# Pool products as three passes of rounded halves, with the split on ScalarE and VectorE

### What is the reference?

```python
POOL_WINDOWS = (2, 4, 8, 16)          # one window for each group of 128 channels

def _pool_mix(u, hist, pos0, w_pool, pool_scale):
    ...
    for g, w in enumerate(POOL_WINDOWS):
        s = cs[:, P + 1:P + 1 + L, sl] - cs[:, P + 1 - w:P + 1 - w + L, sl]
        cnt = jnp.minimum(pos + 1, w).astype(jnp.float32)
        outs.append(s / cnt[None, :, None])
    d = (jnp.concatenate(outs, axis=-1) - u.astype(jnp.float32)).reshape(B, L, N_POOL_GROUPS, POOL_GROUP)
    z = jnp.einsum('blgc,gcd->blgd', d, w_pool.astype(jnp.float32)).reshape(B, L, D_POOL)
    return (z * pool_scale.astype(jnp.float32)).astype(u.dtype)
...
    mixed = jnp.concatenate([o_attn * jax.nn.silu(g_attn), o_pool * jax.nn.silu(g_pool)], axis=-1)
    y = mixed @ w_out
```

### Which lines change?

Each group's difference is split into a high half, a copy rounded to fp32r on ScalarE, and a low half, the rest, by a subtraction on VectorE. The halves lie in the buffers `sA` and `sB`; the low half overwrites the difference. The pool weights are split likewise, once, after the first query unit. A pool product becomes three fp32r matmuls: the first two want the high half, the third the low half. In each engine's order the split of group s stands ahead of the eviction of the next group's first unit ("u", chunk 0), and for the last group ahead of the eviction of its second gate unit. The first product of the third group in the order moves one projection unit later. The small tiles of the modulation now share memory with the high halves of the pool weights, and the load of the gate rows waits for the last unit, no longer for the last difference.

```diff
--- before.py
+++ after.py
@@ -86,7 +86,9 @@
     for s, g in enumerate(GROUPS):
         for c in range(NCH):
             units.append(("u", g, c))
-            if s and c == 0:
+            if s in (1, 2) and c == 0:
+                units.append(("z", GROUPS[s - 1], 0))
+            if s == 3 and c == 1:
                 units.append(("z", GROUPS[s - 1], 0))
             if s and c == (2 if s == 2 else 1):
                 units += [("z", GROUPS[s - 1], 1), ("z", GROUPS[s - 1], 2)]
@@ -142,6 +144,9 @@
 TRANSPOSED_IN = {PLACES[8 * j // 3 + 2]: j for j in range(PAIRS - 1)}
 TRANSPOSED_IN[NU + 1] = PAIRS - 1
 T_SLICES = (1, 5)
+
+POOL_SPLIT = {unit_index("u", GROUPS[s + 1], 0): s for s in range(3)}
+POOL_SPLIT[unit_index("gp", GROUPS[3], 1)] = 3
 
 WITHIN = {}
 for n in SLOTS:
@@ -279,6 +284,7 @@
     uext = place("uext", [P, UW], at=r_u)
     sA = place("sA", [P, UW], at=r_u + UB * 4)
     sB = place("sB", [P, UW], at=r_u + 2 * UB * 4)
+    d_split = [place(f"d_split{i}", [P, TOK], F32R, at=r_u + (1 + i) * UB * 4) for i in range(2)]
     gateB = place("gateB", [P, 2, D], at=r_u)
 
     w_raw = place("w_raw", [P, RAW, KT, P])
@@ -306,15 +312,17 @@
     PT2b = place("PT2b", [P, 256], at=r_part + 512 * 4)
     PT3b = place("PT3b", [P, 256], at=r_part + 768 * 4)
     wp = place("wp", [P, 4, P])
+    wp_lo = place("wp_lo", [P, 4, P], F32R, at=top[0] - 4 * P * 4)
     vnew = place("vnew", [P, NSEQ, P])
     PT3 = place("PT3", [P, 256])
     consts = place("consts", [P, 9 * KT + P + 9 + 24 + 4 + 4 + 2])
     cT = consts[:, 0:9 * KT].rearrange("p (k s) -> p k s", s=9)
     ident, sel, bT, psc, skp, sks = (consts[:, a:b] for a, b in CONST_PARTS)
-    thc = place("thc", [P, KT, 9])
-    cpad = place("cpad", [P, KT, 32])
-    shT = place("shT", [P, KT, 9])
-    s1T = place("s1T", [P, KT, 9])
+    r_wp = region(4 * P * 4)
+    wp_hi = place("wp_hi", [P, 4, P], F32R, at=r_wp)
+    cpad = place("cpad", [P, KT, 32], at=r_wp)
+    thc, shT, s1T = (place(name, [P, KT, 9], at=r_wp + KT * 32 * 4 + m * KT * 9 * 4) for m, name in enumerate(("thc", "shT", "s1T")))
+    assert KT * 32 * 4 + 3 * KT * 9 * 4 <= 4 * P * 4
     psc2 = place("psc2", [P, 4])
     nsp = place("nsp", [P, 4])
     nss = place("nss", [P, 2])
@@ -371,6 +379,7 @@
     hx_done = sem("hx_done"); hlo_v = sem("hlo_v"); dve_free = sem("dve_free"); rope_done = sem("rope_done")
     d_done = sem("d_done"); max_done = sem("max_done"); p_done = sem("p_done"); pt2_done = sem("pt2_done"); mix_done = sem("mix_done")
     vte_done = sem("vte_done"); mlo_v = sem("mlo_v"); mlo_p = sem("mlo_p"); r_done = sem("r_done"); g_done = sem("g_done"); wlo_v = sem("wlo_v"); wlo_e = sem("wlo_e"); consts_v = sem("consts_v")
+    wph_done = sem("wph_done"); wpl_done = sem("wpl_done"); dhi_done = sem("dhi_done"); dlo_done = sem("dlo_done")
 
     pool_step = sem("pool_step"); rstd_done = sem("rstd_done"); wlo_done = sem("wlo_done"); hlo_p = sem("hlo_p"); sum_done = sem("sum_done")
     yb_done = sem("yb_done")
@@ -407,6 +416,9 @@
         else:
             eng.wait_ge(wlo_done, b + 1 - sum(x < b for x in DVE_LOW))
 
+
+    def d_parts(g):
+        return (d_split[0], d_split[1], sB) if g % 2 == 0 else (d_split[1], d_split[0], sA)
 
     block = nc.Block()
     with block as block:
@@ -537,7 +549,7 @@
             store_u(3)
             for k in range(RAW, KT):
                 load_w_out(k)
-            sp.wait_ge(d_done, 4)
+            sp.wait_ge(unit_done, NU)
             sp.wait_ge(st_u, 32 * 4)
             sp.wait_ge(st_rows, 16)
             sp.dma_start(gateB[:, 0, :], g_rows[0:1, :].to_broadcast([P, D])).then_inc(ld_gate, 16)
@@ -713,10 +725,17 @@
                 bank = unit_bank(n)
                 wait_bank(n)
                 if kind == "z":
-                    pe.wait_ge(d_done, GROUPS.index(j) + 1)
-                    pe.wait_ge(ld_small, 16)
-                    dd = sB if j % 2 == 0 else sA
-                    mm = pe.matmul(bank[:, 0:CW], wp[:, j, :], dd[:, cols(c)], start=True, stop=True)
+                    high, low, _ = d_parts(j)
+                    if j == GROUPS[0] and c == 0:
+                        pe.wait_ge(wph_done, 1)
+                        pe.wait_ge(wpl_done, 1)
+                    if c == 0:
+                        pe.wait_ge(dhi_done, GROUPS.index(j) + 1)
+                    pe.matmul(bank[:, 0:CW], wp_hi[:, j, :], high[:, cols(c)], start=True, stop=False)
+                    pe.matmul(bank[:, 0:CW], wp_lo[:, j, :], high[:, cols(c)], start=False, stop=False)
+                    if c == 0:
+                        pe.wait_ge(dlo_done, GROUPS.index(j) + 1)
+                    mm = pe.matmul(bank[:, 0:CW], wp_hi[:, j, :], low[:, cols(c)], start=False, stop=True)
                 else:
                     b = block_of(n)
                     w = b % 2
@@ -1031,6 +1050,16 @@
                         act.activation(uext[:, UE:UW].rearrange("p (s t) -> p s t", t=HIST + LS)[:, :, HIST:],
                                        src[:, PW2:CW].rearrange("p (s t) -> p s t", t=LS), ACT.Copy).then_inc(act_free, 1)
 
+            def pool_weights_high():
+                act.wait_ge(ada_done, 6)
+                act.wait_ge(ld_small, 16)
+                act.activation(wp_hi[:], wp[:], ACT.Copy).then_inc(wph_done, 1)
+
+            def pool_high(s):
+                high, _, d = d_parts(GROUPS[s])
+                act.wait_ge(d_done, s + 1)
+                act.activation(high[:], d[:, 0:TOK], ACT.Copy).then_inc(dhi_done, 1)
+
             def first_keys(i):
                 k1, _ = keys_of(i)
                 w = 512 if i < NQ else 256
@@ -1111,7 +1140,11 @@
                 if n in TRANSPOSED_IN:
                     first_keys(2 * TRANSPOSED_IN[n])
                     first_keys(2 * TRANSPOSED_IN[n] + 1)
+                if n in POOL_SPLIT:
+                    pool_high(POOL_SPLIT[n])
                 evac_unit(n)
+                if n == unit_index("q", 0, 0):
+                    pool_weights_high()
                 if n in after:
                     evac_ada(after[n])
                 if UNITS[n] == ("z", GROUPS[3], 0):
@@ -1265,6 +1298,15 @@
 
                 dve.scalar_tensor_tensor(d[:, SEQ:TOK].rearrange("p (s t) -> p s t", t=LS), samples(s), 1.0 / w, samples(uext),
                                          ALU.mult, ALU.subtract).then_inc(d_done, 1)
+
+            def pool_weights_low():
+                dve.wait_ge(wph_done, 1)
+                dve.tensor_tensor(wp_lo[:], wp[:], wp_hi[:].bitcast(F32), ALU.subtract).then_inc(wpl_done, 1)
+
+            def pool_low(s):
+                high, low, d = d_parts(GROUPS[s])
+                dve.wait_ge(dhi_done, s + 1)
+                dve.tensor_tensor(low[:], d[:, 0:TOK], high[:].bitcast(F32), ALU.subtract).then_inc(dlo_done, 1)
 
             def evac_v(m):
                 dve.wait_ge(vt_done, m + 1)
@@ -1403,8 +1445,12 @@
                 if n in TRANSPOSED_IN:
                     last_keys(2 * TRANSPOSED_IN[n])
                     last_keys(2 * TRANSPOSED_IN[n] + 1)
+                if n in POOL_SPLIT:
+                    pool_low(POOL_SPLIT[n])
                 if not any(n in units for units in WITHIN.values()):
                     evac_unit(n)
+                if n == unit_index("q", 0, 0):
+                    pool_weights_low()
                 if kind == "gp" and c == NCH - 1 and j != GROUPS[3]:
                     pool_mean(j)
                 for m in after.get(n, []):
```

### What did one profiled run look like?

One profiled execution on the slowest core, in us unless ns is written; L12 is line 12 of the kernel. 1 busy time (PEld: TensorE's weight loads), 2 busy tenths in 40 slices (PEclk: granted clock), 3 DMA queues, 4 the chain that ended last, 5 costly groups with the idle time before them and its releaser, 6 DMA issues.

```text
span 430.9 us, 6719 instructions
## 1 busy us (share of the span) xinstructions
PE 416.3 (97%) x2601; PEld 366.9 (85%) x2601; DVE 267.9 (62%) x531; ACT 128.2 (30%) x314; POOL 128.5 (30%) x103
## 2 busy tenths in 40 slices
PE   8699999999999999999999999999999999999993
PEld 3477889989999999899999998999988888888883
DVE  6646683111137766737766455685588988888875
ACT  2847632220210003434245163362472000000000
POOL 1368742201223220283241322521002333333300
PEclk9999999999999999999999999999999999999997
DMA  8999700608511301201200120102483122222231
GB/s 285 427 413 412 269 2 0 245 4 247 186 50 60 108 33 51 54 8 51 53 3 8 49 55 6 51 0 58 104 275 118 64 105 86 86 84 82 80 145 51
DMA packets 24071, 48.14 MB, mean 112 GB/s; under 512 B 11364, under 2 KB 14884, under 8 KB 22728
## 3 DMA queue, kind: packets, MB, share of 16 engines
q1 hardware_dynamic: 24040, 47.72, 32.2%
HBM read 41.71 MB, written 6.36 MB: 112 GB/s over the span
## 4 chain that ended last, share of the span: by engine, by line
PE 91%; DMA 3%; ACT 2%; DVE 2%; SPq 1%; issue 1%; POOL 1%; DVEq 0%; POOLq 0%; ACTq 0%
PE proj_ps L729 16%; PE proj_ps L730 15%; PE proj_ps L731 15%; PE proj_ps L859 8%; PE proj_ps L861 8%; PE proj_ps L860 8%; DMA wada<-w_ada 3%; PE s_ps L765 3%; PE s_ps L593 2%; PE proj_ps L719 2%; PE s_ps L788 2%; PE proj_ps L687 1%; PE proj_ps L674 1%; PE proj_ps L675 1%; PE o_ps L812 1%
## 5 line engine op out<-in xcount | busy, mean ns | idle before, releaser
L729 PE MATMUL proj_ps<-h_hi,w_hi 128*128 128x384 f32 x384 | 133.4, 347 | 0.0
L731 PE MATMUL proj_ps<-h_hi,w_lo 128*128 128x384 f32 x384 | 129.1, 336 | 0.0
L730 PE MATMUL proj_ps<-h_lo,w_hi 128*128 128x384 f32 x384 | 129.1, 336 | 0.0
L1474 POOL TENSOR_TENSOR w_lo<-w_raw,w_hi 128x1024 fp32r<-128x1024 f32 x16 | 41.1, 2571 | 137.1 <-ACT w_hi L1004 137.0
L729 PEld LDWEIGHTS proj_ps<-h_hi,w_hi 128*128 128x128 f32 x384 | 72.3, 188 | 2.9 <-issue 1.1
L730 PEld LDWEIGHTS proj_ps<-h_lo,w_hi 128*128 128x128 f32 x384 | 72.3, 188 | 0.8
L731 PEld LDWEIGHTS proj_ps<-h_hi,w_lo 128*128 128x128 f32 x384 | 72.2, 188 | 0.0
L859 PE MATMUL proj_ps<-wo_hi,m_hi 128*128 128x512 f32 (+1 forms) x152 | 59.0, 388 | 0.0
L861 PE MATMUL proj_ps<-wo_hi,m_lo 128*128 128x512 f32 (+1 forms) x152 | 58.4, 384 | 0.0
L860 PE MATMUL proj_ps<-wo_lo,m_hi 128*128 128x512 f32 (+1 forms) x152 | 58.4, 384 | 0.0
L1247 DVE SCALAR_TENSOR_TENSOR mixed<-th,proj_ps 128x384 f32<-128x384 f32 x24 | 13.3, 553 | 56.9 <-ACT th L1018 56.9
(11 more groups left out here) (189 smaller groups left out, 596.9 us busy)
## 6 DMA issues: line engine op xcount, KB each, us to landing
w_raw<-w_in SPq DMA_DIRECT2D x18, 512.0 KB, 5.3
wada<-w_ada SPq DMA_DIRECT2D x8, 1024.0 KB, 20.2
xs<-x_all SPq DMA_DIRECT2D x9, 512.0 KB, 8.8
xf<-x_all SPq DMA_DIRECT2D x9, 512.0 KB, 4.0
wada_late<-w_ada SPq DMA_DIRECT2D x2, 2048.0 KB, 8.9
y_out<-yr SPq DMA_DIRECT2D x8, 512.0 KB, 2.9
wo_raw<-w_out SPq DMA_DIRECT2D x4, 512.0 KB, 3.3
wo_rest<-w_out SPq DMA_DIRECT2D x4, 512.0 KB, 8.5
```

Of the source, the lines that this page charges most:

```text
L729: pe.matmul(bank[:, 0:CW], w_hi[:, w, k, :], hi, start=(k == 0), stop=False)
L730: pe.matmul(bank[:, 0:CW], w_hi[:, w, k, :], lo, start=False, stop=False)
L731: mm = pe.matmul(bank[:, 0:CW], w_lo[:, w, k, :], hi, start=False, stop=(k == KT - 1))
L1474: pool.tensor_tensor(w_lo[:, b % 2], w_raw[:, b % RAW], w_hi[:, b % 2].bitcast(F32), ALU.subtract).then_inc(wlo_done, 1)
```

### How long did it take before?

| | before |
|---|---|
| time, median of 3 runs | 432.78 us (432.03 to 433.84) |
| profiled execution, own time | 432.73 us |
| its span | 430.9 us |
| granted clock, mean | 0.995 |
| TensorE matmul busy | 416.3 us (97%) |
| VectorE busy | 267.9 us (62%) |
| ScalarE busy | 128.2 us (30%) |
| GpSimd busy | 128.5 us (30%) |
| chain that ended last, TensorE's share | 91% |
| of it the plain pool products, L719 | 2% |

### What was expected?

The prediction took TensorE, busy in 97% of the span, to set the end. It summed 432.8 - 1.3 + 4.3 + 1.8 + 0.5 = 438.1, then went slightly below, to 437.5 us, range 434.5 to 439.5.

### What happened to the run time?

New time over old: 1.0214, so slower.

| | before | after |
|---|---|---|
| time, median of 4 runs | 433.02 us (432.03 to 433.84) | 442.06 us (441.44 to 442.35) |
| span of the profiled execution | 430.9 us | 440.2 us |
| granted clock, mean | 0.995 | 0.989 |

The ratio is 1.0214, with a 95% interval of 1.0195 to 1.0232: the change costs 9.0 us. (The table ahead of the change has three of the four runs of the kernel before.) From the page of the kernel after come its span, TensorE's busy time, the granted clock by slices of 11 us, and the chain that ended last.

The account below looks back on a forecast made before the run.

Parts of the forecast that it names:

- Twelve products save at most 1.6 us: Pool products on TensorE: three passes cost 0.52 us against 0.65 plain; twelve save at most 1.6 us, ten of them 1.3.
- The second group's product starts the next unit 3.5 to 5.1 us later; 4.3 taken: Second group's first product: high half at 253.8, low half at 255.1 or 256.7, wanted at 251.1; 4.3 us charged.
- the upper of the two cases: Second group's low half on VectorE ends at 256.7, held until GpSimd's w_lo ends at 255.37, instead of at 255.1.
- A wait in front of a product is lost in full: TensorE, busy in 97% of the span with almost no gap: any wait before a pool product adds fully to the time.
- The last group loses 1.8 us: Last group's first product: low half until 314.2, third pass to 314.4, where the plain product was done at 312.6.
- The first group is ready in time, and the third waits about 0.5 us for a bank: First and third groups' products: no split wait charged; unit behind the third's wants its first product's bank, 0.5 us allowed, unmeasured.
- The strongest way to end not slower, 431.2 us, is that the splits slip in front of the queued work or overlap other TensorE work: Both splits: only the shorter products would show, 431.2 us; chances given were faster 0.04, within half a per cent 0.07.

### Why the prediction came out too low

The prediction said slower, from 432.8 to 437.5 us, with 439.5 as its upper end. It came 9.0 us slower, at 442.06 against 433.02. The direction and the place were right: the main cause of the slowdown is that each group's difference is now split into a high half by ScalarE and a low half by VectorE, and these splits stand behind other work in the two engines' order, so that TensorE stands before the first product of the second and of the last group, and then runs at half its clock for some 3 us after each stand. With the second group's product one unit later and the last group's split ahead of the output weights' copies, and nothing else changed, the kernel takes 431.22 us instead of 442.06 (the kernel before took 432.25 beside it).

Point by point:

- *Twelve products save at most 1.6 us.* About right. With both waits gone the kernel was 1.0 us under the one before (ratio 0.9981, 0.9969 to 0.9993), with a bank wait of 0.3 us (0.5 by the starts) still in it.
- *The second group's product starts the next unit 3.5 to 5.1 us later; 4.3 taken.* The mechanism was right, the size was not. TensorE wanted the product at 251.06 and got the high half at 253.80, 2.74 later. It then stood from 254.22 to 256.54, 2.32, for the low half: 5.06 in all. That is the upper of the two cases, with VectorE held until GpSimd's w_lo, the low half of the next projection weights, had ended. The low half took 2.80 us where the same instruction takes 1.36 with GpSimd idle, and it ended 1.22 after GpSimd's op. The forecast took the middle, and then went below its own sum "as the hold by GpSimd may not come". It came in the changed kernel and in all four experiments (2.80 to 2.84), while the other three groups' low halves, with GpSimd idle, took 1.35 to 1.36 in all of them. The kernel before has a like case: a subtraction on VectorE of only 128x15 elements, started while a w_lo ran from 208.33 to 211.46, ended at 211.49, 2.36 us later. The Trainium skill, page SBUF — State Buffer, section Who interferes with whom, says that a VectorE instruction with two SBUF inputs contends with a GpSimd instruction that reads SBUF, and that the order of issue decides who blocks. These traces agree: the VectorE instruction, the second to start, ended late.
- *A wait in front of a product is lost in full.* This is the step that failed: it counted the wait alone and put what follows a wait at nothing. Behind the second group's stand the matmuls went 0.32 us apart instead of 0.17, at a granted clock of 0.50, from 256.54 to about 259.8. The last pass took 0.49 us instead of 0.17, and the six matmuls and six transposes behind it 2.94 (257.03 to 259.97) instead of 1.61 (251.76, one step ahead of 251.93, to 253.37): 1.65 us more. Behind the last group's stand the clock was 0.51 from 321.2 to 324.6, and the attention work took 3.35 us instead of 1.91, 1.44 more. Together 3.1 us that the sum had no term for; with them, and with 5.1 instead of 4.3 for the second group, the prediction's own sum of 438.1 would give 442.0. With TensorE kept busy by repeated products during the waits, and the splits as late as ever, both stretches ran at 1.00 and the kernel took 438.71 us, 3.35 less (2.9 from the unit ahead of the second group's product to the end of the span). The Trainium skill, page TensorE: Matmul & The Clock Gate, section Why this matters for your kernels, warns that idle gaps between bursts of matmuls bring the half rate back. The second group's trace agrees that they do, but the waits here, of 2.57 and 2.16 us, were each shorter than the gaps that the section names, and those of the last group, 0.40 and 1.17 us, far shorter.
- *The last group loses 1.8 us.* The wait term was right: TensorE was 6.20 us behind the kernel before ahead of that group's first products and 8.05 behind after them, 1.85 us. What came on top is the slow stretch above.
- *The first group is ready in time, and the third waits about 0.5 us for a bank.* Right: TensorE passed the first group without a wait. The bank wait shows as 0.33 us of idle time, and as 0.49 by the starts (304.18 to 304.67); its size had been a guess.
- *The strongest way to end not slower, 431.2 us, is that the splits slip in front of the queued work or overlap other TensorE work.* That is not what the change did, but the kernel with both moves did it, with the last group's split in front and the second group's behind one more projection unit, and took 431.22 us. That the two numbers meet is luck: the saving was 1.0 us and not 1.6, and the kernel before took 432.25 us beside it and not 432.8.

The sum as measured: 6.66 for the second group (5.06 of standing, 1.65 of slow clock, less what the shorter product gives), 1.85 of waits and 1.44 of slow clock for the last, less some 0.6 by the other products and the end: 9.3 us of span.

The two moves add up: measured from the unit ahead of the second group's product to the end of the span, moving that product gave 8.2 us, moving the last group's split 3.1, and both 10.1. The slow stretch of 1.44 us behind the last group was gone with either move. The medians, 7.5, 2.7 and 10.8 us under 442.06, say it less well, as the start of the kernel varies by about 1 us between these executions (in both single moves its first 20 us were granted 0.91 of the clock).

Open: why the last group's slow stretch was also gone when only the second group's product was moved, though the waits in front of it stayed. That GpSimd's op holds VectorE was read from the traces, where the two fell together each time, and not tested by taking the op away.

### What carries over to other kernels?

When an operand of a TensorE-bound stream gets a new preparation step, look up in each preparing engine's own order what stands ahead of it, and compare when it would end with when TensorE wants it; the work itself may be free (here about 1 us won) and the place may cost ten times that. Put a second term beside each wait: after TensorE has stood, price the next stretch at half the clock until a trace says otherwise (here 1.4 to 1.7 us each). When a VectorE operation with two SBUF inputs would start while a GpSimd operation reads SBUF, price it as starting when that one ends, and not at the middle (here 2.80 to 2.84 us instead of 1.36, in all five kernels with the split).

### What was not expected of the hardware?

The fall of the clock did not follow from the length of a wait alone. In the changed kernel it fell after waits of 0.40 and 1.17 us before the last group's product (granted 0.51 from 321.2 to 324.6); in the kernel with only the second group's product moved, the same waits of 0.41 and 1.17 us were followed by full clock (1.00 from 315.8 to 319.0). Before the second group's product the same wait of 2.57 us left the clock at 0.99 in the changed kernel, where it fell only behind the second wait, and brought it down at once in the kernel with only the last group's split moved (0.53 from 254 to 257). What sets the difference stays open. With TensorE kept busy during the waits, both slow stretches were gone in the execution that was profiled.
